# The sliding attention's values by halves of the queries, in two banks, and the memory's part first in each visit

### What does this kernel compute?

```python
def swa_attention(q, k, v, q_pos, k_pos, sinks):
    ...
    dist = q_pos[:, :, None] - k_pos[:, None, :]
    valid = (dist >= 0) & (dist < WINDOW) & (k_pos[:, None, :] >= 0)   # WINDOW = 128
    ...
    p = jax.nn.softmax(jnp.concatenate([s, sink], axis=-1), axis=-1)[..., :-1]
    o = jnp.einsum('nbkgqs,nbskd->nbqkgd', p, v.astype(jnp.float32))   # 6 query heads, 2 kv heads, width 64

def mem_attention(q, mk, mv):
    s = jnp.einsum('nthd,nmhd->nhtm', qh, mk.astype(jnp.float32)) * (HEAD_DIM ** -0.5)
    p = jax.nn.softmax(s, axis=-1)
    o = jnp.einsum('nhtm,nmhd->nthd', p, mv.astype(jnp.float32))       # 4 heads, 256 keys
```

### Which lines change?

The values of the sliding attention were four matmuls of 128 keys by 384 columns (three heads by 128 queries) into one bank. Now the queries of a block are taken in two halves of 64. Each half has one matmul for each kv head over a whole block of 128 keys, and one over the 64 further keys that it sees, on the 64 partitions where they lie; each is 192 columns wide. Half 0 goes to bank 1 and half 1 to bank 2, and VectorE reads them with two instructions. In each visit the memory attention's part is put ahead of the sliding attention's, on TensorE, ScalarE and VectorE; in part 0 VectorE makes mo_sum ahead of the evacuation of the projection's tile.

```diff
 def swa_values(q, i):                                   # TensorE
-                for kt in range(2):
+                for e in range(2):
                     for kv in range(NKV):
-                        last = mm(pa[1][HALF_OF[kv], 0:G * P], v_sb[:, i + kt, kv, :],
-                                  pt[:, kv, kt, :, :].rearrange("p a b -> p (a b)"), kt == 0, kt == 1)
+                        mm(pa[1 + e][HALF_OF[kv], 0:G * HD], v_sb[:, i + e, kv, :], pt[:, kv, e, :, HALF_OF[e]], True, False)
+
+                for e in range(2):
+                    for kv in range(NKV):
+                        last = mm(pa[1 + e][HALF_OF[kv], 0:G * HD], v_sb[HALF_OF[e], i + 1 - e, kv, :],
+                                  pt[HALF_OF[e], kv, 1 - e, :, HALF_OF[e]], False, True)
                 last.then_inc(sw_pv, 1)
...
                             if s == ATT_V[q, i]:
+                                mem_values(q, i)
                                 swa_values(q, i)
-                                mem_values(q, i)
...
                             if s == ATT_S[q, i]:
+                                mem_scores(q, i)
                                 swa_scores(q, i)
-                                mem_scores(q, i)
...
 def swa_y32_of(q, i):                                   # VectorE
-                dve.scalar_tensor_tensor(out=o_sum[:], in0=pa[1][:, 0:G * P].rearrange("p (g t) -> p g t", g=G),
-                                         scalar=0.5, in1=gate[:, 0:3, i * P:(i + 1) * P], op0=ALU.mult,
-                                         op1=ALU.mult).then_inc(sw_y32, 1)
+                for e in range(2):
+                    own = slice(i * P + e * HD, i * P + (e + 1) * HD)
+                    last = dve.scalar_tensor_tensor(out=o_sum[:, :, HALF_OF[e]],
+                                                    in0=pa[1 + e][:, 0:G * HD].rearrange("p (g t) -> p g t", g=G),
+                                                    scalar=0.5, in1=gate[:, 0:3, own], op0=ALU.mult, op1=ALU.mult)
+                last.then_inc(sw_y32, 1)
...
+                        if q == 0:
+                            for i in range(NBLK):
+                                if s == ATT_V[q, i]:
+                                    mem_y32_of(q, i)      # ahead of evac(q, name, c)
...
                             if s == ATT_V[q, i]:
+                                if q:
+                                    mem_y32_of(q, i)
                                 swa_y32_of(q, i)
-                                mem_y32_of(q, i)
...
                             if s == ATT_S[q, i]:
+                                mem_max(q, i)
                                 swa_max(q, i)
-                                mem_max(q, i)
```

More of the change, by code:

```diff
@@ L1135, in swa_y_hi, with mem_y_hi @@
                 act.wait_ge(sw_y32, NBLK * q + i + 1)
+                copy(y_hi[:, 3:6, i * P:(i + 1) * P], o_sum[:]).then_inc(sw_yhi, 1)
+            def mem_y_hi(q, i):
+                act.wait_ge(mm_y32, NBLK * q + i + 1)
                 if i == 0:
@@ L1139, in swa_y_hi @@
                         act.wait_ge(proj_done, last_unit((q - 1, f"O1{KPS[-1]}")))
-                copy(y_hi[:, 3:6, i * P:(i + 1) * P], o_sum[:]).then_inc(sw_yhi, 1)
-            def mem_y_hi(q, i):
-                act.wait_ge(mm_y32, NBLK * q + i + 1)
                 gr, p = i // 2, i % 2
@@ L1239, in _ @@
                             if s == ATT_V[q, i]:
+                                mem_y_hi(q, i)
                                 swa_y_hi(q, i)
-                                mem_y_hi(q, i)
                             if s == ATT_T[q, i]:
@@ L1246, in _ @@
                             if s == ATT_S[q, i]:
+                                mem_exp(q, i)
                                 swa_exp(q, i)
-                                mem_exp(q, i)
                 for half in range(2):
@@ L1717, in _ @@
                             if s == ATT_V[q, i]:
+                                if q:
+                                    mem_y32_of(q, i)
                                 swa_y32_of(q, i)
-                                mem_y32_of(q, i)
                             if s == ATT_V[q, i] + 1:
+                                mem_y_lo(q, i)
                                 swa_y_lo(q, i)
-                                mem_y_lo(q, i)
                             if s == ATT_T[q, i]:
```

### Where does the old version spend its time?

The page is one execution under the profiler, slowest core; times in us unless marked ns, Lnnn a source line. Parts: engine busy times, 40 slices in busy tenths (PEclk is TensorE's granted clock), DMA queues, the critical chain, the costliest instruction groups (busy, mean ns, idle before and its releaser), DMA issues.

```text
span 863.5 us, 13678 instructions
## 1 busy us (share of the span) xinstructions
PE 852.6 (99%) x5200; PEld 706.2 (82%) x5200; DVE 465.3 (54%) x1011; ACT 243.8 (28%) x676; POOL 597.2 (69%) x809
## 2 busy tenths in 40 slices
PE   8999999999999999999999999999999999999997
PEld 7999999898877877787887778777777887787785
DVE  6337777875352555676533436765434054577414
ACT  5433413312111443241311323431121034124111
POOL 5899575673978656766769675667278985766671
PEclk9999999999999999999999999999999999999999
DMA  9565322117256223123556422220532632222232
GB/s 324 210 216 176 123 74 73 52 49 284 108 195 244 98 98 123 57 90 110 231 175 230 156 98 98 74 74 25 203 145 98 236 117 74 74 74 74 63 157 97
DMA packets 38641, 114.01 MB, mean 132 GB/s; under 512 B 6000, under 2 KB 12400, under 8 KB 38160
## 3 DMA queue, kind: packets, MB, share of 16 engines
q1 hardware_dynamic: 37856, 112.02, 36.2%
q10 hardware_dynamic: 720, 1.12, 0.4%
HBM read 103.89 MB, written 10.25 MB: 132 GB/s over the span
## 4 chain that ended last, share of the span: by engine, by line
PE 92%; POOL 3%; DVE 2%; DMA 1%; issue 1%; ACT 0%; SPq 0%; DVEq 0%; ACTq 0%; POOLq 0%
PE pj L645 66%; PE pa L645 22%; PE pa L792 2%; DMA w_raw<-in_weights 1%; POOL w_lo L598 1%; PE pa L753 1%; POOL w_lo L610 1%; POOL w_hi L595 1%; DVE c_t L1414 1%; POOL w_hi L609 0%; DVE c_t L1412 0%; POOL rstd L616 0%; PE pa L671 0%; DVE g_t L1324 0%; DVE z_t L1325 0%
## 5 line engine op out<-in xcount | busy, mean ns | idle before, releaser
L598 POOL TENSOR_TENSOR w_lo<-w_raw,w_hi 128x256 fp32r<-128x256 f32 x516 | 408.3, 822 | 10.8
L645 PE MATMUL pj<-h_hi,w_hi 128*128 128x512 f32 (+2 forms) x936 | 335.1, 358 | 3.3 <-POOL w_lo L610 2.0
L645 PE MATMUL pj<-h_hi,w_lo 128*128 128x512 f32 (+2 forms) x936 | 328.2, 351 | 0.0
L645 PE MATMUL pj<-h_lo,w_hi 128*128 128x512 f32 (+2 forms) x936 | 328.1, 351 | 0.0
L595 POOL TENSOR_SCALAR w_hi<-w_raw 128x512 fp32r<-128x512 f32 x258 | 167.5, 667 | 209.7 <-PE pj L645 160.2
L645 PEld LDWEIGHTS pj<-h_hi,w_hi 128*128 128x128 f32 x936 | 176.4, 188 | 35.9 <-issue 11.2
L645 PEld LDWEIGHTS pj<-h_hi,w_lo 128*128 128x128 f32 x936 | 176.3, 188 | 23.2
L645 PEld LDWEIGHTS pj<-h_lo,w_hi 128*128 128x128 f32 x936 | 176.5, 189 | 22.0 <-issue 0.7
L645 PE MATMUL pa<-w_hi,y_hi 128*128 128x512 f32 x160 | 62.6, 392 | 0.0
L645 PE MATMUL pa<-w_lo,y_hi 128*128 128x512 f32 x160 | 62.4, 390 | 0.0
L645 PE MATMUL pa<-w_hi,y_lo 128*128 128x512 f32 x160 | 62.2, 389 | 0.0
(11 more groups left out here) (218 smaller groups left out, 1025.9 us busy)
## 6 DMA issues: line engine op xcount, KB each, us to landing
w_raw<-in_weights SPq DMA_DIRECT2D x130, 512.0 KB, 3.5
res<-in_x_prompt SPq DMA_DIRECT2D x16, 512.0 KB, 7.1
out_y_prompt<-o_nat SPq DMA_DIRECT2D x15, 512.0 KB, 6.1
x_row<-in_x_prompt SPq DMA_DIRECT2D x12, 512.0 KB, 4.0
x_t<-in_xt SPq DMA_DIRECT2D x12, 512.0 KB, 6.3
mkt_s<-in_mkt SPq DMA_DIRECT2D x2, 1024.0 KB, 5.2
memv_c<-in_cache_mv SPq DMA_DIRECT2D x4, 512.0 KB, 7.1
x_t<-in_xt SPq DMA_DIRECT2D x6, 256.0 KB, 8.3
```

Source lines behind the costliest of these rows:

```text
L598: last = pool.tensor_tensor(w_lo[slot][:, part], raw[:, part], w_hi[slot][:, part].bitcast(F32), ALU.subtract)
L645: return pe.matmul(out, lhsT, rhs, start=start, stop=stop)
```

### How long did it take before?

| what | before |
| --- | --- |
| time, median of 3 | 864.6 us (864.43 to 865.27) |
| profiled execution | 865.29 us, span 863.5 us |
| TensorE matmuls busy | 852.6 us, 99% of the span |
| VectorE busy | 465.3 us, 54% |
| ScalarE busy | 243.8 us, 28% |
| GpSimd busy | 597.2 us, 69% |
| granted TensorE clock | 0.999 |
| TensorE's share of the chain that ended last | 92% |

### Did it help?

The kernel needs nearly the same time, 0.45% less.

The changed kernel takes 861.26 us (median of 6, 860.8 to 861.6) against 864.93 us for the kernel before in the same series (median of 6). The ratio is 0.9955, 95% interval 0.9944 to 0.9965: 3.9 us less by the ratio, 3.0 to 4.8 by its interval. The profiled execution has a span of 859.0 us (863.5 before) at a granted clock of 0.998.

What follows compares the result with a forecast made beforehand. TensorE's stream, 99% busy, was taken to bound the kernel. Shorter visits save 1.7 us (0.13 in 12, 0.04 in four), less 0.4 us for small waits: 1.3 us less, 863.3 us, range 860.0 to 865.6.

Steps and rivals of the forecast that it cites:

- took back 0.4 us: Sliding scores' wait for o_sum: the cover fits narrowly, so 0.4 us of the 1.7 us saving was deducted for small waits.
- its 0.35: VectorE's o_sum: each of the two instructions takes about 0.35 us, by the slope between 384 and 256 columns.
- VectorE's softmax order: VectorE in a visit: its extra time and the later softmax lie off the path; no us were counted for them.
- its slower case: Visits: no overlap, 0.05 us overhead and 0.1 drain in 16, 0.1 o_sum wait in 12; 868 us, chance of slower 0.16.
- full overlap: Last four value matmuls of 64 rows in each visit: if they overlapped fully, the kernel would take 860 us.

### Why was the prediction right in direction and off in size?

A visit here is one of the 16 places in TensorE's stream where the values of a block of queries stand, in 12 of them with the scores of the next block behind; nine of these, in parts 1 to 3 of the prompt, are alike and called plain.

**The main cause of the measured 3.9 us** is that the last four value matmuls of each visit now use 64 of TensorE's 128 rows, two in each row half, and the two halves work side by side. Four steps of 0.32 us (384 columns, 128 rows) became four of 0.16 us (192 columns) and two of 0.16 us in which two matmuls run: 0.32 us less in each of 16 visits. With the same 16 instructions, banks and order but all 128 rows in the last four, the kernel took 864.68 us, 0.9988 of before, against 861.26 us and 0.9955. With those four and the memory's scores moved into one row half, it took 878.97 us, with the kernel before at 865.99 beside it (one run each): side by side is the point, not the smaller matmul.

**It needs the order as well.** Halves with the sliding part first took 864.92 us (0.9995 of before), the order without the halves 864.79 us (0.9991). Each change of a tile's height costs about 0.16 us on TensorE (0.10 in the last step ahead of it, 0.05 in the first behind it). With the memory first, the 64-row values stand against the 64-row scores and a visit has as many changes as before. With the sliding part first it has two more, 0.31 us, and the gain is gone. In the visits without scores the values add one change and the gain is 0.16 us. The Trainium skill, "TensorEngine Tiling (Array Packing)", section "Key Properties", has it that a change of tiling mode drains TensorE. The traces agree in so far as each change costs those 0.16 us; that it is a drain which costs them, no run here shows.

**The step that failed:** the forecast took it that TensorE's queue keeps its order, so that only the seam between the two value matmuls of one row half and the two of the other, which stand behind them in the program, would overlap; it gave 0.52 us for the last four value matmuls and 0.13 us saved in a visit. They overlap in full: the group takes 0.37 us (775.89 to 776.26), and before the losses below 0.32 us is saved in a visit, two and a half times the forecast. With the two halves alternating in the program the kernel took 861.83 us (0.9958), no less. With all of this work in one row half, where these four start one by one, matmuls of the sliding scores start at 794.24 us and on, ahead of memory scores that come before them in the program (794.39 to 794.88). The Trainium skill, "TensorE: Matmul & The Clock Gate", section "The mechanism", says that matmuls start strictly in program order; that trace shows otherwise across row halves, and the measurement decides.

**The wait for o_sum was mis-sized.** The sliding scores wait until VectorE has made o_sum out of the values. The forecast had o_sum end 0.84 us behind the values and the memory's scores cover 0.97 us, and took back 0.4 us for all visits. The first is right (0.86 us, 776.26 to 777.12; the two instructions take 0.62 us as forecast, though twice its 0.35 would be 0.70). The cover is not: 0.97 us was read where a projection tile stood behind the memory's scores and made their last step 0.10 us longer. With more 64-row work behind them and no wait they take 0.86 us, and nothing is left over. The wait costs 0.11 us in each of the nine plain visits and 1.4 us in all. With the first scores released by the first half of o_sum the plain visit fell from 4.10 to 3.99 us and the time to 860.01 us. This error went against the first, so that of 0.32 us a plain visit keeps 0.20.

**What was right:** TensorE's stream bounds the kernel, the first group of value matmuls stays serial at its 0.16 us a step (0.69 us forecast for all four; 0.76 from 775.13 to 775.89, with the change of height in it), and VectorE's softmax order had no effect on the path that shows (the stretches between the visits changed by at most 0.04 us, but for the one with the late weight tile).

**What it did not count:** a change of tile height, which it priced at 0.1 us in its slower case only, costs 0.16 us, but only the four visits without scores have one more; they save 0.16 us, where 0.04 was forecast. In part 0, the first quarter of the prompt, the order removes a wait for o_sum (with the order alone the visit of block 2 fell from 4.95 to 4.43 us) and brings in another: in block 0 the memory's scores wait for mq_sb, which VectorE now makes behind mo_sum, and the visit takes 4.34 us where it took 4.31.

**The number.** The forecast gave 863.3 us, 1.3 us of gain; measured were 861.26 us and 3.9 us by the ratio. That lies within its range of 860.0 to 865.6, whose lower end it had set by full overlap. Its largest chance, 0.44, was on a change within 0.2%; the measured 0.45% had 0.40. That the time lies well inside the range is in part luck, as the second error hid part of the first: without the wait the kernel took 860.01 us, the end of the range.

**What stays open:** the visits account for 3.2 us of the gain in the traces, and the measured interval of 3.0 to 4.8 us holds that. A 1.15 us wait for a weight tile from GpSimd at 667.8 us of the kernel before is absent after. It is absent too where the values alone were changed, with the sliding part first, and that kernel was no faster than before (0.9995), so it is not shown to belong to the change.

### What carries over to other kernels?

Where a matmul's contraction has rows known to be zero, cutting it to 64 rows pays only if there is work for the other 64 rows near it; it need not be the next instruction, since here a row half took work three matmuls ahead. Group the work by tile height and count the changes of it, since two more per visit ate the whole gain here. When TensorE's part gets shorter, ask which small wait it now runs into: here the release of the banks, which a first half released earlier took away.

### What did the runs show of the hardware that was not expected?

- Two row halves of TensorE take matmuls out of program order against each other: in the kernel with the memory's scores in one row half, a sliding-score record starts at 794.24, and memory-score records, which come before it in the program, at 794.39 to 794.88.
- Column halves do not do that for these float32 matmuls: two of 64 by 64 tiles in the same row half and different column halves start 0.16 us apart, as far as two 128-row ones of 192 columns.
- A change between 128-row and 64-row tiles costs about 0.16 us, as much as a float32 matmul of 128 rows and 192 columns takes in the stream. A change of width alone costs nearly as much: where the kernel before goes from the projection's tiles of 128 by 128 to value tiles of 128 by 64, the last step ahead is 0.32 us instead of 0.23 (778.03 to 778.35) and the first one behind 0.37 instead of 0.32.
